# A hybrid encoder block on 8 cores: four moves of statistics and of the last stage's units

## The chip, the cores and the metric

The kernel runs on the 8 cores of one Trainium2 chip. Each core works on 1024 of the 8192 tokens and on no data of another core; the only overlap is a halo of 32 tokens ahead of its own. The metric is the device time of one execution in microseconds, that of the slowest core. Lower is better.

## The reference

One layer of an encoder with `D_MODEL` 2048, `D_FF` 5632, a convolution of width 31 and position blocks of 128:

```python
h = h + 0.5 * swiglu(rmsnorm(h, ffn1_norm), ffn1_w_gate, ffn1_w_up, ffn1_w_down)
n = rmsnorm(h, mix_norm); z = n @ w_in          # u_a, v_a, glu_a, glu_b, gate_a, gate_b
y_a = spatial_gating(u_a, v_a, sgu_ln_g, sgu_ln_b, sgu_w, sgu_b) @ w_a_proj
y_b = conformer_conv(glu_a, glu_b, dw_w, dw_b, conv_ln_g, conv_ln_b) @ w_b_proj
m = sigmoid(gate_a) * y_a + sigmoid(gate_b) * y_b
h = h + m @ w_out
h = h + 0.5 * swiglu(rmsnorm(h, ffn2_norm), ffn2_w_gate, ffn2_w_up, ffn2_w_down)
g = sigmoid(rmsnorm(h, ple_norm) @ w_ple_gate)
h = h + g * (p @ w_ple_proj)
return rmsnorm(h, final_norm)
```

`conformer_conv` is a gated linear unit, a causal depthwise convolution, a LayerNorm over the channels and a silu. `rmsnorm` divides by the root of the mean square over the 2048 channels plus 1e-6.

## The kernel before

Activations lie with channels on the 128 partitions: the residual stream `h` is 16 chunks (`dc`) of 128 channels by two halves, A and B, of 512 tokens each, f32. `xn` is its normalized bf16 copy. All weights come as 256-column tiles of 1 MB in bf16 through a ring of 6 slots, in one fixed order; GpSimd (POOL) issues them (L1276) and waits, in program order, until TensorE has finished with the slot. The input, the spill and reload of `h` and the output go through SyncE's queue. A matmul unit is 16 accumulating matmuls of 512 columns into one of 6 rotating PSUM banks; banks 6 and 7 are for statistics. TensorE (PE) runs the stages one after the other: first feed-forward (gate, up, down in three slices), mixer for A, mixer for B, output projection, second feed-forward, embedding stage (`ple`).

Every engine's program is written out in order, and each instruction waits on counting semaphores; `at(...)` gives the count of a named event.

**RMS statistics.** ScalarE (ACT) squares each chunk (L646), POOL adds the 16 squares up (`sums`, L1194), PE multiplies the sum by a matrix of 1/D in f32 (`stat`, L397), which sums over channels, ACT takes the root (`std`, L655), VectorE (DVE) the reciprocal (`recip`, L856) and then makes the 16 chunks of `xn` (L861). There are nine such steps: `f1` B, and A and B each for `mix`, `f2`, `ple` and `fin`. For `f1` A, PE adds the squares itself, chunk by chunk (L615), and the halo's statistics (`stat_h`, L405) stand right behind; on ACT, A's root stands behind the halo's square (L650).

**Where B's statistics stand.** In the first feed-forward PE starts with three tile pairs on A, then the same on the halo (`H`), then on B. `stat("f1", B)` stands behind A's gate 3. In the other stages `stat(s, B)` stands behind the first gate of A.

**Mixer.** Each pass ends with 8 steps `ga` (gate unit pair, projection pair on `ya`) and 8 steps on `yb`. DVE makes the convolution, POOL adds `y` and its square (L1211, L1214), and `conv_stats` (L485, L488) has two f32 matmuls behind the projection of step 5. ACT copies the mean (L793), DVE forms the variance (L1065), ACT takes the root (L795), DVE the reciprocal (L1067) and normalizes `y` (L1073, L1077), ACT writes `yb` with silu (L804), and PE waits for the last chunk of `yb` before the first projection on it.

**Embedding stage.** 32 units in the order A 0 to 7, B 0 to 7, A 8 to 15, B 8 to 15: 16 matmuls (`pg`) on `xn` and 2 (`pp`) on the embedding. ACT takes the sigmoid (L825), DVE multiplies and adds to `h` (L1144, L1147), ACT squares. `stat("fin", A)` stands behind B 9. DVE then writes A's outputs (`final`, L1134), three to four per unit, in the last five units, and B's 16 behind its reciprocal; SyncE sends them (L1316) through 8 output buffers.

## Time and profile before

| | |
|---|---|
| median of 2 runs | 3231.79 us (3231.18 to 3232.4) |
| profiled execution, its own time | 3259.95 us |
| its span (slowest core, 6) | 3258.4 us |
| spans of all cores | 3223.1 to 3258.4 us |
| PE busy | 3164.3 us, 97% |
| DVE, ACT, POOL busy | 36%, 16%, 12% |
| chain that ended last | PE 95%, DVE 2%, DMA 1%, POOL 1% |

The page describes the slowest core of one profiled execution. A matmul's duration contains its way through the array, so matmuls that follow each other overlap; the distance between two starts tells what one costs. In a timeline, a row is a run of like instructions with its start, its length, and in brackets how long the engine was idle before and what ended that.

### The profile page before, as it was taken

The page shows a single profiled execution, that of the slowest core. Times are in us where ns is not written, and L with a number is a line of the kernel's source. Part 1 is how long each engine was busy: PE and PEld are TensorE (multiplying, and loading weights), DVE is VectorE, ACT ScalarE, POOL GpSimd, SP SyncE. Part 2 cuts the span into 40 slices and gives each one's busy share as a digit, 9 for nine tenths or more (in the row PEclk, how much of TensorE's full clock was granted, in tenths as well). Part 3 has the DMA queues.
Part 4 walks back from the last instruction along what each step waited for, and adds up shares of the span by engine and source line. Part 5 has one row for each costly group of instructions (what it writes and reads, how often), then busy time and mean ns, then how long its engine had stood idle before and what let it go on. Part 6 is the DMA issues. An engine that isn't in the chain of part 4 may idle for free.

```text
span 3258.4 us, 42337 instructions; the slowest of 8 cores (3223.1 to 3258.4 us)
## 1 busy us (share of the span) xinstructions
PE 3164.3 (97%) x16838; PEld 1459.3 (45%) x16838; DVE 1173.9 (36%) x1689; ACT 515.2 (16%) x1055; POOL 406.0 (12%) x483
## 2 busy tenths in 40 slices
PE   4999999999999999999999999999999999999996
PEld 1444444444444444444444444444444444444442
DVE  2211210121115678852398863241111011210467
ACT  2100000000013432012352012120000000000232
POOL 2000000000013031110032110230000000000432
PEclk9999999999999889999999999999999999999998
DMA  8545544454447559989869989954454445453533
...
DMA packets 54850, 328.65 MB, mean 101 GB/s; under 512 B 7680, under 2 KB 7936, under 8 KB 18688
## 3 DMA queue, kind: packets, MB, share of 16 engines
...
q8 instruction: 137, 2.24, 0.3%
...
## 4 chain that ended last, share of the span: by engine, by line
PE 95%; DVE 2%; DMA 1%; POOL 1%; issue 1%; ACT 0%; SPq 0%; POOLq 0%; DVEq 0%; ACTq 0%
PE ps L391 91%; PE ps L478 3%; DMA hh<-xh 1%; POOL rs L1194 1%; DVE G L1134 1%; DVE rs L856 0%; PE ps L397 0%; DVE xn L861 0%; PE ps L549 0%; POOL rs L1211 0%; PE ps L485 0%; DVE h L925 0%; ACT sq L646 0%; PE ps L488 0%; DVE tmp L1144 0%
## 5 line engine op out<-in xcount | busy, mean ns | idle before, releaser
L391 PE MATMUL ps<-xn,ring 128*128 128x512 bf16 x8960 | 1984.9, 382 | 5.4 <-DVE xn L861 4.2
L391 PEld LDWEIGHTS ps<-xn,ring 128*128 128x128 bf16 x8960 | 878.4, 98 | 1074.9 <-issue 78.2
L391 PE MATMUL ps<-G,ring 128*128 128x512 bf16 (+1 forms) x4288 | 793.9, 346 | 0.0
L391 PEld LDWEIGHTS ps<-G,ring 128*128 128x128 bf16 x4288 | 368.1, 97 | 423.4 <-issue 1.1
L877 DVE TENSOR_TENSOR G<-tmp,ps 128x512 bf16<-128x512 f32 x176 | 121.0, 688 | 1068.6 <-PE ps L391 1068.6
L666 ACT ACTIVATE tmp<-ps 128x512 f32<-128x512 f32 x176 | 105.1, 597 | 1471.2 <-PE ps L391 1471.2
L925 DVE SCALAR_TENSOR_TENSOR h<-ps,h 128x512 f32<-128x512 f32 x192 | 132.5, 690 | 458.9 <-PE ps L391 458.9
L979 DVE SCALAR_TENSOR_TENSOR h<-xn,dww_sb,h 128x512 f32<-128x512 bf16 x300 | 225.8, 819 | 0.0
L979 DVE SCALAR_TENSOR_TENSOR h<-G,dww_sb,h 128x512 f32<-128x512 bf16 x300 | 222.5, 808 | 0.0
L1194 POOL TENSOR_TENSOR rs<-rs,sq 128x512 f32<-128x512 f32 x135 | 162.8, 1206 | 206.0 <-ACT sq L646 200.6
L646 ACT ACTIVATE sq<-h 128x512 bf16<-128x512 f32 x151 | 92.7, 627 | 231.1 <-DVE h L925 122.4
L1276 POOL DMA_DIRECT2D ring<-win x96 | 51.8, 541 | 542.7 <-PE ps L391 466.4
L391 PE MATMUL ps<-ring,xn 128*128 128x512 bf16 x512 | 113.2, 385 | 0.0
L391 PE MATMUL ps<-h,ring 128*128 128x512 bf16 x512 | 113.1, 379 | 0.0
L711 ACT ACTIVATE G<-ident,dww_sb 128x128 bf16<-128x128 bf16 x372 | 110.7, 387 | 2.6 <-PE ps L478 2.4
L774 ACT ACTIVATE tmp<-ps 128x512 f32<-128x512 f32 x64 | 37.8, 597 | 438.9 <-PE ps L391 438.8
L861 DVE SCALAR_TENSOR_TENSOR xn<-h,vecs_sb,rs 128x512 bf16<-128x512 f32 x128 | 103.6, 869 | 0.3
L478 PE MATMUL ps<-G 128*128 128x512 bf16 x372 | 91.1, 407 | 0.0
L1054 DVE TENSOR_TENSOR tmp<-tmp,ps 128x512 f32<-128x512 f32 x32 | 22.0, 688 | 160.7 <-PE ps L391 160.7
L391 PEld LDWEIGHTS ps<-ring,xn 128*128 128x128 bf16 x512 | 50.7, 99 | 62.3 <-issue 8.0
L391 PEld LDWEIGHTS ps<-h,ring 128*128 128x128 bf16 x512 | 50.1, 98 | 60.4
L1276 POOL DMA_DIRECT2D ring<-f1g x22 | 11.8, 535 | 447.7 <-PE ps L391 367.7
...
## 6 DMA issues: line engine op xcount, KB each, us to landing
ring<-win POOLq DMA_DIRECT2D x96, 1024.0 KB, 10.6
ring<-f1g POOLq DMA_DIRECT2D x22, 1024.0 KB, 10.0
ring<-f1u POOLq DMA_DIRECT2D x22, 1024.0 KB, 13.3
ring<-f2g POOLq DMA_DIRECT2D x22, 1024.0 KB, 9.3
ring<-f2u POOLq DMA_DIRECT2D x22, 1024.0 KB, 12.2
ring<-f1d POOLq DMA_DIRECT2D x16, 1024.0 KB, 9.8
ring<-wa POOLq DMA_DIRECT2D x16, 1024.0 KB, 10.0
ring<-wb POOLq DMA_DIRECT2D x16, 1024.0 KB, 10.3
```

What stands on the lines that cost most here:

```text
L391: ins = e.matmul(out, lhs(k), rhs(k), start=(first and k == 0), stop=(k == nk - 1), skip_group_check=True)
L478: ins = e.matmul(ps[:, b, :], dg[p][:, j, k - k0, :], zt[p][:, zi, 2 + k:2 + k + TN], start=(k == 0), stop=(k == CW - 1), skip_group_check ...
L646: e.activation(sq[:, i, :], h[:, x, dc, :], AF.Square).then_inc(sq_ok, ev(sq_ok, (s, x, dc)))
L666: e.activation(tmp[:, i, :], ps[:, banks.where[use], :], AF.Silu).then_inc(gate_ok, ev(gate_ok, use, [("bank", use)]))
L711: ins = e.activation(dg[p][:, j, k - k0, :], ident[:, :], AF.Identity, scale=dww[:, c, k:k + 1])
L774: e.activation(tmp[:, i, :], ps[:, banks.where[use], :], AF.Sigmoid).then_inc(gate_ok, ev(gate_ok, use, [("bank", use)]))
L861: e.scalar_tensor_tensor(xn[:, x, dc, :], h[:, x, dc, :], vecs[:, vi, dc:dc + 1], rs[:, x, :], ALU.mult, ALU.mult).then_inc(xn_ok, ev(xn_o ...
L877: e.tensor_tensor(gbuf[:, f % 16, x, :], tmp[:, tmps.where[gate], :], ps[:, banks.where[up], :], ALU.mult).then_inc(g_ok, ev(g_ok, (s, x, ...
L925: e.scalar_tensor_tensor(h[:, x, dc, :], ps[:, banks.where[use], :], 0.5, h[:, x, dc, :], ALU.mult, ALU.add).then_inc(h_ok, ev(h_ok, (s, i ...
L979: ins = e.scalar_tensor_tensor(R1[:, c, :], z[:, 2 + k:2 + k + TN], dww[:, c, k:k + 1], R1[:, c, :], ALU.mult, ALU.add)
L1194: e.tensor_tensor(rs[:, x, :], rs[:, x, :], sq[:, sqs.where.get((s, x, dc), 0), :], ALU.add).then_inc(sum_ok, ev(sum_ok, (s, x, dc), [("sq ...
L1276: e.dma_start(out=ring[:, t % NS, 0:nk_of(t) * 256], in_=wd[name][j]).then_inc(w_ld[t % NS], 16)
```

## The change

- **Start.** ACT takes A's root ahead of the wait for the halo and its square. `stat_h("f1")` moves behind A's gate 0 on PE. DVE no longer waits for the halo's load ahead of A's reciprocal. POOL issues the first weight tile when all four quarters of A have landed, not two.
- **`f1` B.** `stat`, root and reciprocal of B stand one gate later (gate 4, product 5), and 10 instead of 5 chunks of `xn` follow product 5.
- **Last square.** POOL adds squares 1 to 14 only (`sums` stops ahead of chunk 15). `stat` waits for that sum, does the f32 matmul, waits for square 15 and adds it by a bf16 matmul with `onesD`.
- **LayerNorm.** `conv_stats` moves from behind projection 5 to behind gate unit 6; on ACT the gate's two sigmoids go ahead of the mean's copy. The first unit on `yb` waits chunk by chunk.
- **Embedding stage.** New order: A 0 to 7, B 0 to 3, A 8 to 15, B 4 to 7, then B 8 to 15 for the first 256 tokens, then for the last 256: 40 units. `stat("fin", A)` stands behind B 5. In the half units PE adds B's squares itself, two units behind, into bank 7 or 6, each begun by POOL's sum of chunks 0 to 7. Root, reciprocal and outputs of B go by halves, the first half's from unit 34 on; A's outputs are spread over units 23 to 31. A one-column root ahead of the last square has its table loaded early. Outputs take 8 rotating buffers, 48 transfers in place of 32.

The diff, cut to its core (context is thinned, in the rewritten functions only the new lines stand):

```diff
@@ -129,10 +129,12 @@
 def ple_units():
-    for lo, hi in ((0, 8), (8, 16)):
-        for x in (A, B):
-            for dc in range(lo, hi):
-                yield x, dc
+    for x, d0, d1, lo, hi in ((A, 0, 8, 0, TN), (B, 0, 4, 0, TN), (A, 8, 16, 0, TN), (B, 4, 8, 0, TN),
+                              (B, 8, 16, 0, 256), (B, 8, 16, 256, TN)):
+        for dc in range(d0, d1):
+            yield x, dc, lo, hi
 def chunks_of(units):
@@ -393,9 +396,11 @@
 def stat(s, x):
-    e.wait_ge(sum_ok, at(sum_ok, (s, x, NDC - 1)))
-    e.matmul(ps[:, 6 + x, :], onesF[:, :], rs[:, x, :], start=True, stop=True,
-             skip_group_check=True).then_inc(mm_ok, ev(mm_ok, (s, "stat", x)))
+    e.wait_ge(sum_ok, at(sum_ok, (s, x, NDC - 2)))
+    e.matmul(ps[:, 6 + x, :], onesF[:, :], rs[:, x, :], start=True, stop=False, skip_group_check=True)
+    e.wait_ge(sq_ok, at(sq_ok, (s, x, NDC - 1)))
+    e.matmul(ps[:, 6 + x, :], onesD[:, :], sq[:, sqs.where.get((s, x, NDC - 1), 0), :], start=False, stop=True,
+             skip_group_check=True).then_inc(mm_ok, ev(mm_ok, (s, "stat", x), [("sq", (s, x, NDC - 1))]))
 def stat_h(s):
@@ -431,8 +436,10 @@
                 mm_ok, ev(mm_ok, use, [("w", t)]))
-            if i == 0 and x == A and kind == "gate" and f == (3 if s == "f1" else 0):
+            if i == 0 and x == A and kind == "gate" and f == (4 if s == "f1" else 0):
                 stat(s, B)
+            if s == "f1" and x == A and f == 0 and kind == "gate":
+                stat_h(s)
 for x, q in down_units(i, halo):
@@ -496,13 +503,17 @@
             NDC).then_inc(mm_ok, ev(mm_ok, use, [("w", t)]))
-def proj_mms(p, side, j, src):
+def proj_mms(p, side, j, src, first=False):
     t, wt = weight((p, "mixp", side, j))
...
         b = bank(use)
-        mms(ps[:, b, :], lambda k: wt[:, k, l * 128:(l + 1) * 128], lambda k: src[:, k, :],
-            NDC).then_inc(mm_ok, ev(mm_ok, use, [("w", t)]))
+        for k in range(NDC):
+            if first and l == 0:
+                e.wait_ge(yb_ok, at(yb_ok, (p, k)))
+            ins = e.matmul(ps[:, b, :], wt[:, k, l * 128:(l + 1) * 128], src[:, k, :], start=(k == 0),
+                           stop=(k == NDC - 1), skip_group_check=True)
+        ins.then_inc(mm_ok, ev(mm_ok, use, [("w", t)]))
 def glu(p, c):
@@ -563,17 +574,15 @@
         gate_mms(p, 0, n)
+        if n == 6:
+            conv_stats(p)
         if n == 0:
...
         proj_mms(p, 0, n, ya)
-        if n == 5:
-            conv_stats(p)
 gate_mms(p, 1, GB_ORDER[0])
...
     gate_mms(p, 1, GB_ORDER[n])
-    if n == 1:
-        e.wait_ge(yb_ok, at(yb_ok, (p, NDC - 1)))
-    proj_mms(p, 1, GB_ORDER[n - 1], yb[p])
+    proj_mms(p, 1, GB_ORDER[n - 1], yb[p], n == 1)
 proj_mms(p, 1, GB_ORDER[7], yb[p])
@@ -591,23 +600,42 @@
+    def quarter_stat(dc, lo):
+        e.wait_ge(sq_ok, at(sq_ok, ("fin", B, dc, lo)))
+        b = 7 if lo == 0 else 6
+        e.matmul(ps[:, b, 0:256], onesD[:, :], sq[:, sqs.where.get(("fin", B, dc, lo), 0), 0:256], start=False,
+                 stop=(dc == NDC - 1), skip_group_check=True).then_inc(
+            mm_ok, ev(mm_ok, ("fin", "qstat", dc, lo), [("sq", ("fin", B, dc, lo))]))
+    units = list(ple_units())
+    for n, (x, dc, lo, hi) in enumerate(units):
         t, wt = weight(("wpg", dc // 2))
...
+        use = ("pg", x, dc, lo)
         b = bank(use)
...
+        mms(ps[:, b, 0:hi - lo], lambda k: wt[:, k, l * 128:(l + 1) * 128], lambda k: xn[:, x, k, lo:hi],
             NDC, True, ("ple", x) if dc == 0 else None).then_inc(mm_ok, ev(mm_ok, use, [("w", t)]))
...
+        use = ("pp", x, dc, lo)
         b = bank(use)
...
+        mms(ps[:, b, 0:hi - lo], lambda k: wpp[:, k, dc * 128:(dc + 1) * 128],
+            lambda k: pTb[:, k, x * TN + lo:x * TN + hi], 2).then_inc(mm_ok, ev(mm_ok, use))
+        if (x, dc) == (B, 5):
             stat("fin", A)
...
+        if n == 25:
+            e.wait_ge(sum_ok, at(sum_ok, ("fin", B, 7)))
+            e.matmul(ps[:, 7, 0:256], onesF[:, :], rs[:, B, 0:256], start=True, stop=False,
+                     skip_group_check=True)
+            e.wait_ge(std_ok, at(std_ok, ("fin", A)))
+            e.matmul(ps[:, 6, 0:256], onesF[:, :], rs[:, B, 256:TN], start=True, stop=False,
+                     skip_group_check=True)
+        if n > 25:
+            quarter_stat(units[n - 2][1], units[n - 2][2])
+    quarter_stat(NDC - 2, 256)
+    quarter_stat(NDC - 1, 256)
 e.wait_ge(consts_ok, 4)
@@ -616,7 +644,6 @@
                            [("sq", ("f1", A, dc))]))
-stat_h("f1")
 ffn("f1", "mix")
@@ -686,7 +713,7 @@
         square(s, B, dc)
-if s == "f1" and i == 0 and x == A and 2 * j + fl == 3:
+if s == "f1" and i == 0 and x == A and 2 * j + fl == 4:
     std(s, B)
@@ -788,14 +815,14 @@
         e.wait_ge(ya_ok, at(ya_ok, (p, NDC - 1)))
+    for dm in (2 * n, 2 * n + 1):
+        gate_sigmoid(p, 0, dm)
     if n == 6:
...
             std_ok, ev(std_ok, (p, "conv")))
-    for dm in (2 * n, 2 * n + 1):
-        gate_sigmoid(p, 0, dm)
 for c in y_done[p]:
@@ -817,30 +844,45 @@
 def ple():
+    def fin_square(x, dc, lo, hi):
+        e.wait_ge(h_ok, at(h_ok, ("ple", x, dc, lo)))
+        if x == A or dc < 8:
+            square("fin", x, dc)
+            return
+        i = sq_take(("fin", B, dc, lo))
+        e.activation(sq[:, i, 0:256], h[:, B, dc, lo:hi], AF.Square).then_inc(
+            sq_ok, ev(sq_ok, ("fin", B, dc, lo)))
+    def quarter_std(lo):
+        e.wait_ge(mm_ok, at(mm_ok, ("fin", "qstat", NDC - 1, lo)))
+        e.activation(rs[:, B, lo:lo + 256], ps[:, 7 if lo == 0 else 6, 0:256], AF.Sqrt, bias=EPS).then_inc(
+            std_ok, ev(std_ok, ("fin", B, lo)))
     units = list(ple_units())
...
+    for n, (x, dc, lo, hi) in enumerate(units):
+        use = ("pg", x, dc, lo)
         i = tmp_take(use)
...
+        e.activation(tmp[:, i, 0:hi - lo], ps[:, banks.where[use], 0:hi - lo], AF.Sigmoid).then_inc(
             gate_ok, ev(gate_ok, use, [("bank", use)]))
...
+            fin_square(*units[n - 1])
+        if n == 22:
             std("fin", A)
...
+        if n == 34:
+            quarter_std(0)
+    e.activation(rstdh[:, 0:1], rstdh[:, 0:1], AF.Sqrt, bias=EPS)
+    fin_square(*units[-1])
+    quarter_std(256)
 for dc in range(NDC):
...
     square("f1", A, dc)
+std("f1", A)
 e.wait_ge(xh_ld, 16)
@@ -896,11 +938,9 @@
 if i == 0 and x == A and s == "f1":
-    if f == 4:
+    if f == 5:
         recip(s, B)
         xns(s, vi, B, 0, 6)
-    if f == 5:
-        xns(s, vi, B, 6, 11)
 elif i == 0 and x == A and j < 2:
@@ -908,7 +948,7 @@
         if i == 0 and x == A and f == (5 if s == "f1" else 3):
-            xns(s, vi, B, 11 if s == "f1" else 15, 16)
+            xns(s, vi, B, 6 if s == "f1" else 15, 16)
 nb = 0
@@ -1125,35 +1165,49 @@
+def final(x, d0, d1, lo, hi):
+    e.wait_ge(rstd_ok, at(rstd_ok, ("fin", x, lo)))
+    for dc in range(d0, d1):
+        use = ("out", x, dc, lo)
+        i, freed = ots.take(use)
+        if freed:
+            e.wait_ge(freed[0], 16 * freed[1])
+        e.scalar_tensor_tensor(outs[:, i, 0:hi - lo], h[:, x, dc, lo:hi], vecs[:, V_FIN, dc:dc + 1],
+                               rs[:, x, lo:hi], ALU.mult, ALU.mult).then_inc(o_ok, ev(o_ok, use))
+def fin_recip(x, lo, hi):
+    e.wait_ge(std_ok, at(std_ok, ("fin", A) if x == A else ("fin", B, lo)))
+    e.reciprocal(rs[:, x, lo:hi], rs[:, x, lo:hi]).then_inc(rstd_ok, ev(rstd_ok, ("fin", x, lo)))
 def ple():
...
+    for n, (x, dc, lo, hi) in enumerate(ple_units()):
+        gate, use = ("pg", x, dc, lo), ("pp", x, dc, lo)
         i = tmps.where[gate]
+        w = hi - lo
         e.wait_ge(gate_ok, at(gate_ok, gate))
...
+        e.tensor_tensor(tmp[:, i, 0:w], tmp[:, i, 0:w], ps[:, banks.where[use], 0:w], ALU.mult).then_inc(
+            pg_ok, ev(pg_ok, (x, dc, lo), [("bank", use)]))
+        e.wait_ge(pg_ok, at(pg_ok, (x, dc, lo)))
+        e.tensor_tensor(h[:, x, dc, lo:hi], h[:, x, dc, lo:hi], tmp[:, i, 0:w], ALU.add).then_inc(
+            h_ok, ev(h_ok, ("ple", x, dc, lo), [("tmp", gate)]))
         if n < 6:
...
+        if n == 22:
+            fin_recip(A, 0, TN)
+        if n == 23:
+            final(A, 0, 3, 0, TN)
+        if 24 <= n < 29:
+            final(A, 2 * n - 45, 2 * n - 43, 0, TN)
+        if 29 <= n < 32:
+            final(A, n - 16, n - 15, 0, TN)
+        if n == 34:
+            fin_recip(B, 0, 256)
+        if n >= 35:
+            final(B, 3 * n - 105, NDC if n == 39 else 3 * n - 102, 0, 256)
+    fin_recip(B, 256, TN)
+    final(B, 0, NDC, 256, TN)
 e.memset(ones1[:, :], 1.0).then_inc(consts_ok, 1)
@@ -1162,7 +1216,6 @@
 e.wait_ge(vecs_ld, 16)
-e.wait_ge(xh_ld, 16)
 e.wait_ge(ident_ok, 1)
@@ -1184,7 +1237,7 @@
 def sums(s, x, lo, hi):
-    for dc in range(lo, hi):
+    for dc in range(lo, min(hi, NDC - 1)):
         if dc:
@@ -1226,7 +1279,7 @@
                 channel_multiplier=1).then_inc(ident_ok, 1)
-e.wait_ge(x_ld[A][1], 16)
+e.wait_ge(x_ld[A][3], 16)
 for t, (name, j) in enumerate(order):
@@ -1274,9 +1327,9 @@
         e.dma_start(out=ring[:, t % NS, 0:nk_of(t) * 256], in_=wd[name][j]).then_inc(w_ld[t % NS], 16)
-    sums("fin", B, 2, 8)
+    sums("fin", B, 2, 4)
     sums("fin", A, 8, NDC)
-    sums("fin", B, 8, NDC)
+    sums("fin", B, 4, 8)
 def sp_prog(e):
@@ -1309,13 +1362,15 @@
     back(B, 3)
-    for x in (A, B):
+    for x, lo, hi in ((A, 0, TN), (B, 0, 256), (B, 256, TN)):
         for dc in range(NDC):
-            n = x * NDC + dc
-            e.wait_ge(o_ok, at(o_ok, (x, dc)))
-            e.dma_start(out=oTv[:, dc, x * TN:(x + 1) * TN], in_=outs[:, n % 8, :]).then_inc(o_out[n % 8], 16)
+            use = ("out", x, dc, lo)
+            i = ots.where.get(use, 0)
+            e.wait_ge(o_ok, at(o_ok, use))
+            e.dma_start(out=oTv[:, dc, x * TN + lo:x * TN + hi], in_=outs[:, i, 0:hi - lo]).then_inc(
+                o_out[i], 16 * ev(o_out[i], use, [("out", use)]))
     for i in range(8):
-        e.wait_ge(o_out[i], 64)
+        e.wait_ge(o_out[i], 96)
 def z_view(p, c):
```

## Rows read from the trace of the kernel before

**Rows 1.** Spans and granted clocks of the cores, two of eight.
```profile
core 1: 3230.7 us, clock 0.992
core 6: 3258.4 us, clock 0.983
```

**Rows 2.** Who waited for whom: us in total, times, longest us.
```profile
PE ps L485 <- POOL rs L1211: 10.3, 2, 5.3
```

**Rows 3.** Timeline, start: start us, us, engine, line, operation [idle before].
```profile
42.99 0.63 ACT L650 ACTIVATE sq<-hh 128x512 bf16<-128x512 f32 x1 [12.72 <-DMA hh<-xh]
...
47.66 10.69 DVE L861 SCALAR_TENSOR_TENSOR xn<-h,vecs_sb,rs 128x512 bf16<-128x512 f32 x16
...
48.56 32.52 PE L391 MATMUL ps<-xn,ring 128*128 128x512 bf16 x112 [4.21 <-DVE xn L861]
...
84.57 1.20 PE L397 MATMUL ps<-rs,onesF 128*128 128x512 f32 x2 [3.49 <-POOL rs L1194]
...
104.46 4.96 PE L391 MATMUL ps<-xnh,ring 128*128 128x32 bf16 x192
...
109.26 1.02 PE L391 MATMUL ps<-xn,ring 128*128 128x512 bf16 x4
```

**Rows 4.** DMA issues at 14.0 and 58.9 us, last us to landing.
```profile
ring<-f1g POOLq DMA_DIRECT2D x1, 1024.0 KB, 17.9
...
ring<-f1u POOLq DMA_DIRECT2D x1, 1024.0 KB, 21.9
```

**Rows 5.** A stretch: length, engines' busy us, clock, DMA share, GB/s.
```profile
75.00:80.00 5.00, 5.00 (x25) 2.24 (x23) 0.69 (x1) 3.31 (x6) 4.43 (x5) 1.00 0.49 86
```

**Rows 6.** Timeline ahead of the mixer.
```profile
1035.60 0.63 ACT L646 ACTIVATE sq<-h 128x512 bf16<-128x512 f32 x1 [3.95 <-DVE h L925]
...
1037.73 2.02 PE L397 MATMUL ps<-rs,onesF 128*128 128x512 f32 x2 [4.78 <-POOL rs L1194]
...
1039.55 4.42 PE L391 MATMUL ps<-xn,ring 128*128 128x512 bf16 x16
```

**Rows 7.** Timeline around the convolution's statistics, first pass.
```profile
1434.09 1.26 POOL L1211 TENSOR_TENSOR rs<-rs,h 128x512 f32<-128x512 f32 x1
...
1435.49 2.05 PE L485 MATMUL ps<-rs,onesF 128*128 128x512 f32 x2 [5.31 <-POOL rs L1211]
...
1439.04 7.81 PE L391 MATMUL ps<-xn,ring 128*128 128x512 bf16 x32
...
1446.69 7.07 PE L391 MATMUL ps<-h,ring 128*128 128x512 bf16 x32
...
1475.09 1.52 ACT L804 ACTIVATE G<-h,vecs_sb 128x512 bf16<-128x512 f32 x2 [0.89 <-DVE h L1077]
...
1481.22 7.07 PE L391 MATMUL ps<-G,ring 128*128 128x512 bf16 x32
```

**Rows 8.** Timeline of the embedding stage: start, last unit, outputs.
```profile
3104.17 1.10 PE L397 MATMUL ps<-rs,onesF 128*128 128x512 f32 x2 [1.51 <-POOL rs L1194]
...
3226.39 0.59 PE L391 MATMUL ps<-Cc,G 128*128 128x512 bf16 x2
...
3242.60 10.69 DVE L1134 SCALAR_TENSOR_TENSOR G<-h,vecs_sb,rs 128x512 f32<-128x512 f32 x16 [0.17 <-DVE rs L856]
```

**Rows 9.** Groups by line: count, busy us, mean ns, idle before.
```profile
L877 DVE TENSOR_TENSOR G<-tmp,ps 128x512 bf16<-128x512 f32 x176 | 121.0, 688 | 1068.6 <-PE ps L391 1068.6
L856 DVE RECIPROCAL rs<-rs 128x512 f32<-128x512 f32 x10 | 33.5, 3349 | 46.9 <-ACT rs L655 46.8
L655 ACT ACT_TABLE_LOAD x6 | 7.7, 1283 | 15.6 <-PE ps L397 15.6
L888 DVE TENSOR_TENSOR G<-tmph,ps 128x64 bf16<-128x64 f32 x22 | 4.8, 221 | 24.0 <-ACT tmph L679 24.0
```

**Rows 10.** DMA queue of the outputs, 3242 us to the end: packets, MB, share.
```profile
q1 hardware_dynamic: 2304, 4.20, 79.8%
```

**Rows 11.** A stretch of core 6, columns as in rows 5.
```profile
1060.00:1200.00 140.00, 140.00 (x824) 62.62 (x823) 99.74 (x148) 58.74 (x193) 23.19 (x21) 0.81 0.55 83
```

More of the change, by code:

```diff
@@ L274, in build_nc @@
     dgs = Slots("dg", 3, marks)
+    ots = Slots("out", 8, marks)
     vecs_ld = sem("vecs_ld")
@@ L840, in act_prog @@
             square("f1", A, dc)
+        std("f1", A)
         e.wait_ge(xh_ld, 16)
         square_h("f1")
-        std("f1", A)
         std_h("f1")
@@ L1186, in sums @@
         def sums(s, x, lo, hi):
-            for dc in range(lo, hi):
+            for dc in range(lo, min(hi, NDC - 1)):
                 if dc:
@@ L1325, in build_nc @@
     progs = (pe_prog, act_prog, dve_prog, pool_prog, sp_prog)
-    rings = (banks, tmps, tmphs, sqs, zts, dgs)
+    rings = (banks, tmps, tmphs, sqs, zts, dgs, ots)
     for _ in range(2):
```

38 lines of the change are left out of this document (removed).

## The prediction

> **What bounds the kernel now.** I read the spans and clocks of all cores first. Core 1 needs 3230.7 us at a granted clock of 0.992, core 6 needs 3258.4 us at 0.983 [rows 1]. The page is of core 6: 0.009 of 3258 us is 29 us, about the whole difference, so core 6 is slow by its clock and not by its program. TensorE (PE) is in use nearly without a break, so what can be won is the time in which it waits, the half-rate matmuls behind a wait, and the two ends, where it has nothing yet or nothing any more. The view of who waited for whom gives the two waits ahead of the conv statistics, 10.3 us in all [rows 2]. The timelines give the others with their surroundings: the start, where nothing runs on xn before 48.56 us [rows 3]; the root of half B at 84.57 us with a wait of 3.49 us [rows 3]; the same root ahead of the mixer, 4.78 us [rows 6]; ahead of the embedding stage, 1.51 us [rows 8]; and the end, in which the last gate units finish at about 3226.8 us and the span at 3258.4 us, 31.6 us later [rows 8].
>
> A wait costs more than its length. Matmuls of 512 columns follow each other at 0.216 us (160 from 1446.69 to 1481.22 us), but the 32 behind the conv wait need 7.65 us instead of 6.9, and the two statistics ahead of them take 3.55 us from 1435.49 to 1439.04 [rows 7], where the two together need 1.7 at full rate.
>
> **1. Start.** Before, A's root waits on ACT behind the square of the halo (42.99 us), which waits for the halo's load; then come the reciprocal, the xn products 0.66 us apart, and the first gate ends behind the last of them (47.66 + 10.69), near 58.9 us [rows 3]. Now the root depends on A alone. POOL also holds the first two weight loads back until all of A is there, so A need not share the DMA engines; 4.2 MB took all of them 13.1 us at the output [rows 10], and from 6 us on that is near 20 us; root and reciprocal end near 27 us, the 16 xn near 38 us. But the first gate tile is then issued at 21 us, and such a tile took 17.9 us [rows 4]: 39 us. Gate 0 ends near 45 us; the halo's statistics, queued behind it on PE, find the halo there (its bytes are behind A's on the same queue, which is now free earlier). What is late next is weights. The DMA engines were full up to about 77.5 us (from 75 to 80 us their mean share is still 0.49, after it none) [rows 5], and the change moves no byte away, so the third "up" tile still lands at 58.9 + 21.9 = 80.8 us [rows 4]. PE gets through up 0 and unit 1 by 55 us, waits for the second pair of tiles to about 66 us, and has gate 4 done at 80.5 us. B's statistics now stand there, one gate later; POOL's 14 adds (1.3 us each from 59 us on) are ready by 78 us. Up 4 begins at 81.6 us. Before it began at 109.26 less 5.0 for the halo units and less three groups of 3.45 us, 93.9 us [rows 3]: 12.3 us won. B's xn are issued later against PE now; the last of ten comes about 0.5 us late. **11.8 us won**; bounds: 4, if the weights slip by the 7 us by which their issue is held back, and 16, if only POOL's adds (78 us) bound it.
>
> **2. Last square by TensorE.** Each statistics step now waits for POOL's sum up to square 14, does the f32 matmul, and adds square 15 by a bf16 matmul of 0.22 us. Ahead of the mixer the square ends at 1036.23 us and PE went on at 1039.55 us [rows 6]; now it would at 1036.7: **2.8 us**, bounds 0 and 4.8. PE's wait for the late square stays, about 3.3 us, and so does some half rate. Ahead of the embedding stage the last add (1.16 us) and its hand-over go: 1.3 us. Where nothing waited, 0.2 us is added (four times), and a 0.5 us wait goes at one. Net of both **1.2 us**, bounds -1 and 2.5. The slot of the last square is now freed by PE instead of POOL; ACT needs it four squares later, behind the statistics in every stage, so nothing queues there.
>
> **3. Conv statistics one gate later**, in each of two mixer passes. POOL's last add of y starts at 1434.09 and takes 1.26 us [rows 7], the last add of squares is done near 1436.5 us. PE, which began to wait at 1435.49 - 5.31 = 1430.2 us, now first does 32 gate matmuls to 1437.1 us, so its wait goes. From 1430.2 to 1439.04 are 8.8 us, of which 1.7 remain, and 0.75 us of half rate go too: 7.9 us. The other pass waited 10.3 - 5.3 = 5.0 us [rows 2] and gives, with the same 2.6 beside the wait, 7.6. **15.5 us.** What covers it: y's normalization (DVE) and its silu (ACT) must be done when the first projection on yb starts. Before, the last silu ended near 1476.6 and PE was there at 1481.22 us [rows 7]. ACT now does both gate sigmoids ahead of the mean's copy, which starts 0.6 us later than before (1438.2). But DVE then meets its products when their matmuls are done and no longer waits between: subtract, square root and reciprocal to 1446.1, normalization of 2, two products, of 8, two products, of 6, to 1468.3; last silu 1470. PE is there at 1438.9 + 34.5 = 1473.4 us. Margin 3.4 us, and the new wait per chunk lets PE start before the last. Bounds 12 and 16.
>
> **4. Embedding stage.** The columns to multiply are the same, but the last 8 units of B become 16 half units of 18 matmuls with 256 columns each. The trace has 512 columns at 0.216 us and 32 at 4.96/192 = 0.026 us [rows 3], so 256 lie between; I take half, 0.108 us, as the columns and not the weight load bound both. PE gains two f32 half statistics (0.9 us) and 14 small ones inside the stage (1.5 us), 0.2 us for A's square, and I allow 0.5 us where DVE runs behind with A's outputs: last unit at 3229.9 instead of 3226.8 us.
>
> The tail behind it: sigmoid 0.4, DVE backlog 1.9 (per half unit: two operations of 0.42, between 0.22 for 64 columns and 0.69 for 512 [rows 9], and three outputs of 0.40, against PE's 2.05 us; the two table loads of 1.28 us [rows 9] around the first half's root put it 2 us behind and it can't catch up), the two operations 0.95, square 0.5, quarter sum 0.5, root 0.5 (table loaded ahead), reciprocal of 256 columns 1.75 (half of 3.35 for 512 [rows 9] and a little) with its hand-over 1.9, 16 outputs of 256 columns. One of 512 came every 10.69/16 = 0.66 us [rows 8]; half is 0.33, and I add 0.07 as the part that doesn't shrink: 0.40, 6.4 us. Then landing and end: 5.1 us before, with 79.8% of all DMA time taken by outputs [rows 10]; I take 3.5 with half the bytes. Sum 16.5 us, end at 3246.4 us instead of 3258.4: **12.0 us**, bounds 6 and 14. The lower bound is that a packet of 1 KB costs what one of 2 KB does: 2304 packets in 13.1 us of all engines [rows 10], so half as many bytes in as many packets need the same, and the last half's outputs end 6 us later.
> On that the Trainium skill, "DMA: Bandwidth & Descriptors", Specifications, says that transfers from 512 B on run at line rate; by it the time halves with the bytes and the term is 12 us, by equal cost per packet 6. No row here has 1 KB.
> The Trainium skill, "VectorE: DVE Perf Modes", on the TRN2 errata, says SBUF operations pay a fixed latency per instruction, so that small tiles pay it often; that speaks against halves. In the sum it is the 0.07 us per output above.
>
> **Sum.** 11.8 + 2.8 + 1.2 + 15.5 + 12.0 = 43.3 us. Against the profiled execution (3258.4 us span and 1.55 us around it, 3259.95) that is 3216.7 us; the median of the runs, 3231.8 us, is 28 us lower and agrees with core 1, so the forecast is 3188.5 us.
>
> **Rivals.** (a) The start wins only 4 us, as the weights are issued 7 us later and nothing fills the gap: for it, the DMA engines are full to 78 us; against it, A has them alone until then. 3197 us, 0.17. (b) Outputs cost per packet: 3195 us, 0.12. (c) yb late: the DVE chain takes over 3.4 us longer, for instance by meeting POOL on the way; the two passes give back up to 3 us each: 3195 us, 0.07. (d) The change does less than it says at the roots, since PE still waits for the last square at half rate: terms 2 are 0, 3193 us, within the range. (e) Slower than before: 256-column matmuls don't overlap and cost their own duration; one of 512 lasts 0.59 - 0.22 = 0.37 us [rows 8], one of 256 then 0.27. 288 of them at 0.164 us more are 47 us: 3236 us. It decides from 0.26 us per matmul on. Against it the narrow ones already follow at 0.026 us. 0.01. (f) The granted clock of 0.81 that core 6 had from 1060 to 1200 us [rows 11] comes in timed runs too: 3188.5 + 28 = 3217 us, 0.03; against it, the median before lies at core 1's time.
>
> **Numbers.** The forecast with (d) has 0.60; its own range is 3180 to 3200. With (a) to (c) on one side and a start bound by POOL's adds alone (4 us more) on the other, and with (f) at 3217 us left out, 8 in 10 lie in 3175 to 3204 us. 2% is 65 us, about what a measurement can tell from no change; no case comes near either bound, (e) crosses to the slower side inside it: faster 0.01, same 0.98, slower 0.01.
>
> **What would show it.** First xn matmul near 39 us, a PE wait for DMA at the second tile pair, up 4 at 81 us; no wait of PE ahead of the conv statistics and none ahead of the first wb projection; a wait near 3.3 us ahead of the mixer; 18 half matmuls in 1.95 us; last unit to end 16.5 us. Wrong would be a first gate ahead of 35 or behind 45 us, PE idle between half units, or outputs more than 0.5 us apart.

## The result, and the profile after

The changed kernel takes 3199.1 us (seven executions, 3198.1 to 3199.7) beside 3231 to 3236 us before; the ratio to before is 0.986, with a 95% interval of 0.982 to 0.990. Against a threshold of 2% it is no change; by the interval it is faster. The forecast was 3188.5 us and its range 3175 to 3204 us: the time is inside, 10.6 us above the forecast.

Executions in which one die ran at a much lower granted clock are left out of every ratio and of every time below, which is the median of the others. Of before's seven remaining times, three stand at 3258 to 3261 us, the time of core 6 in [rows 1], so 0.986 flatters the change; in a later series (e9) none does, and there the ratio is 0.9891 (0.9873 to 0.9909), 35.5 us. The profiled execution of the changed kernel took 3198.11 us. Its slowest core, 7, needs 3196.3 us at a granted clock of 0.996 (the others 3192.0 to 3195.7 us at 0.991 to 0.997). Who waited for whom on core 7's TensorE (us in total, times, longest us):

```profile
PE ps L394 <- DMA ring<-f1u: 24.3, 2, 19.7
...
PE ps L606 <- ACT sq L853: 3.1, 3, 1.8
PE ps L630 <- POOL rs L1247: 2.5, 1, 2.5
PE ps L402 <- ACT sq L673: 2.1, 1, 2.1
PE ps L394 <- DVE xn L903: 0.5, 2, 0.3
```

The 10.3 us ahead of the convolution's statistics [rows 2] are gone from the list. New are L630, the half statistics; L606, the last squares of the half units; and L402, the wait for the last square that the forecast left standing. The first line is the start.

To compare like with like I cut the span at three rows that both kernels have: B's first gate of the first feed-forward (the first matmul on `xn` behind those on `xnh`), and the first and last `pp` matmul of the embedding stage (tile `Cc`). Core 1 of before is beside core 7 of after, both the slowest at a clock above 0.99:

| us | before, core 1 | after, core 7 | won | forecast |
|---|---|---|---|---|
| start to B's first gate | 109.9 | 100.7 | 9.2 | 11.8 |
| from there to the embedding stage | 2968.4 | 2950.1 | 18.3 | 2.8 + 1.2 + 15.5 = 19.5 |
| first to last `pp` | 121.5 | 129.3 | -7.8 | -3.1 |
| from there to the end | 30.9 | 16.2 | 14.7 | 15.1 |
| sum | 3230.7 | 3196.3 | 34.4 | 43.3 |

Two rows missed, the first and the third; in both TensorE has a wait that was not forecast.

**Start**, timeline of TensorE (start us, us, engine, line, operation, [idle before]), then the first "up" tile and the second pair of weight tiles in POOL's timeline, then of the first 100 us the busy share of the DMA engines (in tenths, 40 slices of 2.5 us) and their issues (count, KB each, median us to landing):

```profile
43.40 6.32 PE L394 MATMUL ps<-xn,ring 128*128 128x512 bf16 x16 [19.68 <-DMA ring<-f1u]
49.55 0.56 PE L410 MATMUL ps<-sq,onesD 128*128 128x32 bf16 x16
...
65.06 19.55 PE L394 MATMUL ps<-xn,ring 128*128 128x512 bf16 x80 [4.58 <-DMA ring<-f1u]
84.45 1.02 PE L400 MATMUL ps<-rs,onesF 128*128 128x512 f32 x2
...
85.52 10.52 PE L394 MATMUL ps<-xn,ring 128*128 128x512 bf16 x48
```

```profile
21.78 0.54 POOL L1329 DMA_DIRECT2D ring<-f1u  x1
44.16 0.53 POOL L1329 DMA_DIRECT2D ring<-f1g  x1 [21.84 <-DMA h<-xT]
```

```profile
DMA  1699999929999999999999999999992000000000
...
ring<-f1g POOLq DMA_DIRECT2D x3, 1024.0 KB, 15.1
ring<-f1u POOLq DMA_DIRECT2D x3, 1024.0 KB, 21.4
```

The first "up" tile, issued at 21.78 us, lands 21.4 us later, at 43.2, and only then does the first *gate* start (on the eight cores at 41.5 to 43.7 us), although the gate's own tile, issued at 21.20 us, had been there since 21.20 + 15.0 = 36.2 us. The DMA engines are full from 5 to 75 us but for the slice from 20 to 22.5 us, where A has landed and the first weights are only being issued. The wait of 3.49 us ahead of B's statistics [rows 3] is gone.

**Ahead of the mixer** (answers to [rows 6]) and **around the convolution's statistics** (to [rows 7]):

```profile
1025.47 1.10 PE L400 MATMUL ps<-rs,onesF 128*128 128x512 f32 x2 [0.20 <-POOL rs L1247]
1028.69 0.59 PE L402 MATMUL ps<-sq,onesD 128*128 128x512 bf16 x1 [2.12 <-ACT sq L673]
```

```profile
1392.98 7.07 PE L394 MATMUL ps<-xn,ring 128*128 128x512 bf16 x32
1399.89 1.02 PE L492 MATMUL ps<-rs,onesF 128*128 128x512 f32 x2
1400.75 1.02 PE L495 MATMUL ps<-rs,onesF 128*128 128x512 f32 x2
...
1422.33 13.98 PE L394 MATMUL ps<-xn,ring 128*128 128x512 bf16 x64
1436.14 4.05 PE L514 MATMUL ps<-G,ring 128*128 128x512 bf16 x18
```

The f32 matmul now runs while the last square is still made; the wait for the square stays. Both statistics of the convolution follow the gate at full rate (0.86 us from start to start), and so does the first projection on `yb` at 1436.14 us, with no wait in brackets.

**Embedding stage**, where the half units begin, TensorE's rows and those that explain its wait:

```profile
3139.98 0.60 ACT L682 ACTIVATE rs<-ps 128x512 f32<-128x512 f32 x1
3140.68 3.35 DVE L1180 RECIPROCAL rs<-rs 128x512 f32<-128x512 f32 x1
...
3141.42 1.28 ACT L866 ACT_TABLE_LOAD   x1 [0.84 <-PE ps L394]
...
3142.72 0.60 ACT L866 ACTIVATE tmp<-ps 128x512 f32<-128x512 f32 x1
...
3143.95 0.63 DVE L1190 TENSOR_TENSOR tmp<-tmp,ps 128x512 f32<-128x512 f32 x1
...
3144.68 1.06 DVE L1193 TENSOR_TENSOR h<-h,tmp 128x512 f32<-128x512 f32 x1
...
3145.66 2.96 DVE L1175 SCALAR_TENSOR_TENSOR G<-h,vecs_sb,rs 128x512 f32<-128x512 f32 x3
3145.89 0.63 ACT L673 ACTIVATE sq<-h 128x512 bf16<-128x512 f32 x1 [1.78 <-DVE h L1193]
...
3146.72 1.35 POOL L1247 TENSOR_TENSOR rs<-rs,sq 128x512 f32<-128x512 f32 x1 [1.53 <-ACT sq L673]
...
3148.22 1.19 PE L630 MATMUL ps<-rs,onesF 128*128 128x256 f32 x2 [2.51 <-POOL rs L1247]
...
3149.20 1.06 PE L633 MATMUL ps<-rs,onesF 128*128 128x256 f32 x2
...
3150.06 2.68 PE L394 MATMUL ps<-xn,ring 128*128 128x256 bf16 x16
...
3152.90 1.91 PE L394 MATMUL ps<-xn,ring 128*128 128x256 bf16 x16
```

The rows follow B's unit 7, whose square is the last that the sum needs. ACT has taken A's root and must load the sigmoid's table again (1.28 us), so the sigmoid starts at 3142.72 us. DVE, busy with A's reciprocal (3.35 us from 3140.68 us on), starts the product at 3143.95 us, 1.23 us behind the sigmoid's start where unit 6 had 0.77. Then come the addition, the square and POOL's sum, and PE waits 2.5 us for it. Behind the wait it runs slow: 16 matmuls in 2.68 us against 1.91 in the next unit, at a granted clock of 0.82 from 3145 to 3150 us. That does not follow every time. Core 5 of the same execution waits as long, keeps a granted clock of 1.00, and its stage is 127.6 us in place of 129.3:

```profile
3145.55 0.67 PE L630 MATMUL ps<-rs,onesF 128*128 128x256 f32 x2 [2.52 <-POOL rs L1247]
...
3146.49 1.91 PE L394 MATMUL ps<-xn,ring 128*128 128x256 bf16 x16
```

**The end** (answers to [rows 8] and [rows 10]), and DMA from 3184 to 3197 us:

```profile
3183.53 0.27 PE L606 MATMUL ps<-sq,onesD 128*128 128x256 bf16 x1 [1.78 <-ACT sq L853]
...
3184.38 1.75 DVE L1180 RECIPROCAL rs<-rs 128x256 f32<-128x256 f32 x1
3186.31 6.44 DVE L1175 SCALAR_TENSOR_TENSOR G<-h,vecs_sb,rs 128x256 f32<-128x256 f32 x16 [0.17 <-DVE rs L1180]
```

```profile
q1 hardware_dynamic: 2880, 2.62, 59.8%
```

### The profile page after: what moved, and what is told of

The parts are those of the page before. It is cut to its first block, busy times and chain, and to the rows that moved or that the text cites. A ratio compares the mean times of both kernels' runs of the same rounds, so it can differ in the third digit from the quotient of the medians.

```text
span 3196.3 us, 42866 instructions; the slowest of 8 cores (3192.0 to 3196.3 us)
## 1 busy us (share of the span) xinstructions
PE 3132.4 (98%) x17008; PEld 1469.4 (46%) x17008; DVE 1171.6 (37%) x1722; ACT 519.6 (16%) x1075; POOL 385.3 (12%) x467
## 4 chain that ended last, share of the span: by engine, by line
PE 95%; DVE 1%; DMA 1%; SPq 1%; issue 1%; ACT 0%; POOL 0%; POOLq 0%; DVEq 0%; ACTq 0%
PE ps L394 85%; PE ps L514 7%; PE ps L485 3%; DMA h<-xT 1%; DMA ring<-f1u 1%; DVE xn L903 1%; SPq L1341 0%; DVE G L1175 0%; PE ps L560 0%; PE ps L400 0%; DVE rs L1180 0%; SPq L1338 0%; DVE rs L898 0%; SPq L1339 0%; DVE h L965 0%
## 5 line engine op out<-in xcount | busy, mean ns | idle before, releaser
L394 PE MATMUL ps<-xn,ring 128*128 128x512 bf16 (+1 forms) x8832 | 1913.0, 377 | 24.8 <-DMA ring<-f1u 24.3
L394 PEld LDWEIGHTS ps<-xn,ring 128*128 128x128 bf16 x8832 | 862.4, 98 | 1033.6 <-issue 38.5
L394 PE MATMUL ps<-G,ring 128*128 128x512 bf16 (+1 forms) x4032 | 737.5, 344 | 0.0
L394 PEld LDWEIGHTS ps<-G,ring 128*128 128x128 bf16 x4032 | 343.0, 97 | 393.0 <-issue 0.7
L1247 POOL TENSOR_TENSOR rs<-rs,sq 128x512 f32<-128x512 f32 x119 | 143.0, 1202 | 175.8 <-ACT sq L673 170.8
L485 PE MATMUL ps<-G 128*128 128x512 bf16 x372 | 82.4, 378 | 0.0
## 6 DMA issues: line engine op xcount, KB each, us to landing
ring<-win POOLq DMA_DIRECT2D x96, 1024.0 KB, 10.6
ring<-f1g POOLq DMA_DIRECT2D x22, 1024.0 KB, 10.3
ring<-f1d POOLq DMA_DIRECT2D x16, 1024.0 KB, 10.6
```

The costliest lines, as they stand in the source:

```text
L394: ins = e.matmul(out, lhs(k), rhs(k), start=(first and k == 0), stop=(k == nk - 1), skip_group_check=True)
L485: ins = e.matmul(ps[:, b, :], dg[p][:, j, k - k0, :], zt[p][:, zi, 2 + k:2 + k + TN], start=(k == 0), stop=(k == CW - 1), skip_group_check ...
L1247: e.tensor_tensor(rs[:, x, :], rs[:, x, :], sq[:, sqs.where.get((s, x, dc), 0), :], ALU.add).then_inc(sum_ok, ev(sum_ok, (s, x, dc), [("sq ...
```

## The experiments

A first overview. The last three columns are of the profiled execution. "Gate B" is the start of B's first gate, the mean over the cores; the stage is from first to last `pp` and the tail from there to the end, each the median over the cores. Before has 106.9, 121.5 and 31.1 us on the same measure.

| kernel | time, us | ratio to before (95%) | gate B | stage | tail |
|---|---|---|---|---|---|
| changed kernel | 3199.1 | 0.986 (0.982 to 0.990) | 99.5 | 129.3 | 16.4 |
| *first chip* e1, the same | 3214.3 | 0.990 (0.988 to 0.992) | 100.2 | 128.9 | 16.4 |
| e2 up tile asked for late | 3217.7 | 0.991 (0.988 to 0.993) | 95.7 | 129.8 | 16.3 |
| e3 half statistics one unit later | 3211.0 | 0.989 (0.987 to 0.991) | 100.1 | 127.3 | 16.4 |
| e4 both | 3208.3 | 0.988 (0.986 to 0.990) | 95.4 | 127.3 | 16.3 |
| *second chip* e5 conv move undone | 3215.8 | 0.993 (0.988 to 0.998) | 101.3 | 129.4 | 16.3 |
| e6 last square undone | 3203.1 | 0.987 (0.980 to 0.994) | 101.9 | 127.5 | 16.5 |
| e7 start undone | 3206.1 | 0.988 (0.978 to 0.997) | 101.3 | 129.3 | 16.4 |
| e8 first weights 6 us earlier | 3202.2 | 0.987 (0.973 to 1.000) | 100.8 | 129.4 | 16.4 |
| *third chip* e9, the changed kernel | 3200.3 | 0.989 (0.987 to 0.991) | 101.2 | 129.3 | 16.2 |
| e10, e4 again | 3193.0, 3193.7, 3212.8, 3215.8 | 0.990 (0.986 to 0.994) | 95.7 | 127.3 | 16.3 |
| e11 second pair earlier too | 3197.5 | 0.988 (0.987 to 0.990) | 100.5 | 127.3 | 16.3 |
| *last* e12 embedding stage undone | 3205.3 | 0.991 (0.989 to 0.993) | 101.0 | 121.7 | 28.4 |

The first chip took 3246 us for the kernel before, its die 0 at a granted clock near 0.989; kernels are compared inside a group only. On the second chip the kernel before took 3232.4 us at its lowest (3231.2 in the first series), so its four kernels, e5 to e8, are compared with the changed kernel's 3199.1, though that ran on another chip.

**e1, the yardstick of the first chip.** No edit.

> The changed kernel again, beside the kernel before and the three that follow, as the yardstick for them. Expected: 3199 us, 33 us below the kernel before where that shows about 3232 us. Its profile should again show PE waiting about 19.7 us and 4.6 us for first-layer weight tiles and 2.5 us ahead of the first half statistics.

The 15 us above the first series are the middle stretch of the cores with the lower mean clock: 2965.6 us on core 2 (0.989), 2948.4 on core 4 (0.997).

**e2, the wait for the up tile.**

```diff
                     tg, wg = weight((s, "g", j))
-                    tu, wu = weight((s, "u", j))
...
-                        for kind, t, wt in (("gate", tg, wg), ("up", tu, wu)):
+                        for kind in ("gate", "up"):
+                            t, wt = (tg, wg) if kind == "gate" else weight((s, "u", j))
```

> Edit: in the feed-forwards PE waits for the up tile of a pair ahead of the up matmuls, not together with the gate tile ahead of the gate. Theory P (the start lost its 4 us because PE waits for both tiles of a pair before the first gate): gate 0 starts at about 36 us in place of 43.4, gate 2 at about 59.3 in place of 65.1, and up 2 at 64.9 us when its tile lands, so 3.5 us less in all, about 3195.5 us. Theory D (the DMA engines bound the start, whatever PE waits for first): less than 0.5 us, as the second pair's up tile lands no earlier.

Timeline of core 3 of this kernel:

```profile
36.41 6.11 PE L394 MATMUL ps<-xn,ring 128*128 128x512 bf16 x16 [12.40 <-DVE xn L904]
...
43.74 11.42 PE L394 MATMUL ps<-xn,ring 128*128 128x512 bf16 x48 [0.83 <-DMA ring<-f1u]
59.27 4.92 PE L394 MATMUL ps<-xn,ring 128*128 128x512 bf16 x16 [4.11 <-DMA ring<-f1g]
65.78 14.84 PE L394 MATMUL ps<-xn,ring 128*128 128x512 bf16 x64 [1.58 <-DMA ring<-f1u]
...
81.53 10.52 PE L394 MATMUL ps<-xn,ring 128*128 128x512 bf16 x48
```

The gates now run under the landing of the up tiles, and up 4 starts at 81.53 us: the prediction had 81.6. Gate B is 4.5 us earlier on the mean of eight cores. The times don't settle it on this chip: 3211.1 us in the profiled execution beside e1's 3214.7, but 3217.7 and 3220.8 in the two others, above e1's 3213.8 to 3218.7. So e2 alone shows the mechanism and not a gain in time; e4 and e10 do better.

**e3, the half statistics.** They move from unit 25 to 26, and the first quarter square behind them to unit 27.

```diff
-                if n == 25:
+                if n == 26:
...
-                if n > 25:
+                if n == 27:
+                    quarter_stat(units[24][1], units[24][2])
+                if n > 26:
```

> Edit: the two f32 matmuls that start the half statistics stand behind unit 26 instead of 25, and the first two quarter squares are both added behind unit 27. Theory W (the new wait for POOL's sum of chunk 7 of B costs 2.5 us and 1.8 us of half rate behind it): the sum is there at about the time that PE gets to unit 27, about 3 us less. Theory V (VectorE is behind with A's reciprocal and outputs and holds PE up anyway): the wait only moves to the quarter squares, 0 to 1 us less.

```profile
PE ps L606 <- ACT sq L855: 4.0, 4, 1.8
...
PE ps L630 <- POOL rs L1249: 0.6, 1, 0.6
```

The wait falls from 2.5 to 0.6 us, and 0.9 comes back at a quarter square: on core 1 DVE makes three of A's outputs (2.96 us from 3160.55 us on) ahead of the product of the first half unit. The matmuls behind run at full rate (16 in 1.91 us) on that core, and all eight stages are 127.3 to 127.7 us. That is 2.0 us less than 129.3, but only 0.3 us less than the 127.6 of a core whose clock stayed up behind the wait: most of the gain is the half rate that no longer comes. The times, 3207.5 to 3214.5 us, overlap with e1's.

**e4, both.** The two edits together.

> Both edits, of the gate tile and of the half statistics. The start and the embedding stage are 3000 us apart and should add up: P and W 6.5 us less than the changed kernel, about 3192.5 us; D and V at most 1.5 us less.

6.0 us less than e1 (3207.3 to 3208.3 beside 3213.8 to 3218.7), gate B at 95.4 and the stage at 127.3 us.

**e5, the convolution's statistics back** behind projection 5, and the mean's copy ahead of the sigmoids.

```diff
                     gate_mms(p, 0, n)
-                    if n == 6:
-                        conv_stats(p)
...
                     proj_mms(p, 0, n, ya)
+                    if n == 5:
+                        conv_stats(p)
```

> Edit: the convolution's statistics back behind projection 5, and the mean's copy and root ahead of the two gate sigmoids on ScalarE; the wait per chunk of yb stays. Theory C (the move saves the wait and the half rate behind it in both passes): 15 us more than the changed kernel, about 3214 us. Rival: the saving comes from elsewhere in the mixer and only the bare waits count: 10 us more.

```profile
PE ps L492 <- POOL rs L1264: 10.0, 2, 5.0
```

16.7 us more than the changed kernel's first series; the middle stretch has 14.6 of them (median over the cores, 2964.6 against 2950.0). The forecast's term was 15.5.

**e6, the last square back on POOL.**

```diff
-            e.wait_ge(sum_ok, at(sum_ok, (s, x, NDC - 2)))
-            e.matmul(ps[:, 6 + x, :], onesF[:, :], rs[:, x, :], start=True, stop=False, skip_group_check=True)
-            e.wait_ge(sq_ok, at(sq_ok, (s, x, NDC - 1)))
...
+            e.wait_ge(sum_ok, at(sum_ok, (s, x, NDC - 1)))
+            e.matmul(ps[:, 6 + x, :], onesF[:, :], rs[:, x, :], start=True, stop=True,
...
-            for dc in range(lo, min(hi, NDC - 1)):
+            for dc in range(lo, hi):
```

> Edit: POOL adds all 16 squares again, the statistics are one f32 matmul; the half units of the embedding stage stay as changed. Theory S (the last square by TensorE gains where PE waits, ahead of the mixer 2.8 us and ahead of the embedding stage 1.2 us, and costs 0.2 us at four places): 3 to 4 us more than the changed kernel, about 3202.5 us. Rival: PE still waits for the late square and stays at half rate, so nothing is gained: 0 us.

```profile
PE ps L400 <- POOL rs L1245: 7.1, 4, 4.8
```

4.0 us more; the wait of 4.78 us ahead of the mixer is back, and the middle stretch is 4.6 us longer (medians, 2954.6 against 2950.0). The two terms were 2.8 + 1.2. The stage of 127.5 us is not this edit's doing: on five of the eight cores the matmuls behind the same 2.5 us wait stayed at full rate, on the other three the stage is 129.1 us.

**e7, the start undone**: A's root behind the halo's square on ACT, `stat_h` ahead of the feed-forward, DVE's wait for the halo, B's statistics behind gate 3, POOL's first weights behind two quarters of A.

```diff
+        e.wait_ge(xh_ld, 16)
         square_h("f1")
+        std("f1", A)
...
-                            if i == 0 and x == A and kind == "gate" and f == (4 if s == "f1" else 0):
+                            if i == 0 and x == A and kind == "gate" and f == (3 if s == "f1" else 0):
...
-        e.wait_ge(x_ld[A][3], 16)
+        e.wait_ge(x_ld[A][1], 16)
```

> Edit: the start as before (halo's square ahead of A's root, halo statistics ahead of the feed-forward, B's statistics behind gate 3, first weights behind two quarters of A). Theory: 8 us more than the changed kernel on the slow cores, about 3207 us. Rival: the cores whose halo arrived early in the kernel before (36 us in place of 43) gain little, so 3 us.

Three executions: 3200.3, 3206.1 and 3208.7 us. The spread is the finding. Core 7 of its profile:

```profile
39.09 0.63 ACT L676 ACTIVATE sq<-hh 128x512 bf16<-128x512 f32 x1 [11.25 <-DMA hh<-xh]
```

In this profile the halo's square starts between 35 and 40 us, core by core, and gate B lies between 99.2 and 105.3 us; in the profile of before its square starts between 35.7 and 43.8, and gate B lies between 102.7 and 110.0 us. The old start hangs on the landing of 256 KB among the 16 MB of the first 100 us, and the changed one does not: its gate B lies between 96.7 and 101.2 in its first profile. So the start is worth 1 to 10 us, by execution. On the mean of the cores this profile shows nothing of it (101.3 us, e9 has 101.2); only its slowest core is late, 105.3 against 102.1.

**e8, the first pair of weights behind A's second quarter again**, one line (`x_ld[A][3]` to `x_ld[A][1]`), everything else as changed.

> Edit: of the start, only POOL's wait goes back: the first weight pair is issued when two quarters of A are there. Theory H (holding the weights back costs time): the first pair lands at 37 us in place of 43, up 0 starts some 5 us earlier and the kernel is 4 us faster, about 3195 us. Theory B (the DMA engines are full and the order only decides who comes late): A and the halo land 8 us later, B behind them, and the second pair, which waits for two quarters of B, 2 us later; 0 to 2 us slower.

```profile
15.41 0.57 POOL L1329 DMA_DIRECT2D ring<-f1g  x1 [12.85 <-DMA h<-xT]
```

The slowest core, 1, issues 5.8 us earlier and still starts its first gate at 43.30 us, the changed kernel's time. The seven others start it at 33.3 to 41.0 us (the mean of all eight is 37.3 against 42.6), but nothing comes of it: PE then waits for the second pair to 62.1 to 68.4 us, where the changed kernel waited to 60.1 to 66.3, and gate B is at 100.8 on the mean. The kernel takes 3200.8 to 3202.4 us, no faster and by the medians 3 us slower. In the changed kernel the DMA engines are full nearly throughout (its row above), so an earlier pair has little but the bytes of later transfers to take.

**e9, the yardstick of the third chip.**

> The changed kernel once more, as the yardstick of this chip for the two kernels beside it. On an undisturbed chip it should give the 3199 us it gave first, with B's first gate at 97 to 101 us and 129.3 us from the first to the last product of the embedding stage.

3199.4 to 3200.3 us, as expected.

**e10, both mends again.**

> Both mends again (the up tile asked for only when its first product is next; the half statistics one unit later), on this chip beside the changed kernel. If the two waits of the trace are what the forecast missed, the start gives 4.4 us and the embedding stage 2.0 us: 6.4 us less than the changed kernel, 3193 us, B's first gate near 95.5 us on the mean of the cores and 127.3 us from first to last product. The rival says that the 6.0 us of the first chip came from the clock there; then the median stands within 2 us of the changed kernel's although the trace shows the earlier gate.

Two executions gave 3193.0 and 3193.7 us. In the two others, one pair of neighbouring cores (2 and 3, then 4 and 5) had a granted clock of 0.987 to 0.988 and needed 3209.6 to 3213.9 us, while the other six stayed below 3194.6. So the ratio doesn't separate e10 from e9. The profiled cores do: 3186.1 to 3191.2 us against 3192.4 to 3197.5, gate B is 5.5 us earlier and the stage 2.0 us shorter. With e4 this is the version that beats both kernels: 6 to 7 us below the changed one.

**e11, the second pair of tiles earlier too**: `e.wait_ge(x_ld[B][1], 16)` becomes `x_ld[B][0]` at t = 2.

> As the kernel with both mends, and POOL issues the second pair of weight tiles of the start when the first quarter of B has landed, not the second. Theory D (the DMA engines are full from about 6 to 77 us, so an earlier issue of one transfer takes its bytes from another): the second pair lands earlier by less than it is issued earlier, B's later quarters land later, and B's statistics, which need B's squares, eat what is won; 3193 us plus or minus 2. The rival (the issue time bounds the tile): the second pair is there 3 to 7 us earlier, PE's wait for it goes, B's first gate is at 91 to 93 us and the median near 3189 us.

```profile
28.18 0.53 POOL L1332 DMA_DIRECT2D ring<-f1g  x1 [5.38 <-DMA h<-xT]
...
64.89 0.53 POOL L1332 DMA_DIRECT2D ring<-f1g  x1 [35.66 <-DMA h<-xT]
```

```profile
76.30 5.88 PE L394 MATMUL ps<-xn,ring 128*128 128x512 bf16 x16 [7.07 <-DMA ring<-f1g]
84.13 1.86 PE L400 MATMUL ps<-rs,onesF 128*128 128x512 f32 x2 [1.95 <-POOL rs L1250]
```

The second pair is issued at 28 us in place of 45, and PE's wait for it shrinks to 0.6 us. But the third pair waits for B's second quarter, and that now lands at 64.9 us (in e10 POOL could issue at 59.6): PE waits 7.1 us for it, and 1.95 for B's squares. 3197.5 us, 4 more than e10. Of the two theories both miss: the time is above the 3193 plus or minus 2 of the one, but it is the mechanism of that one, bytes taken from a neighbour, that acts.

**e12, the embedding stage undone** alone: 32 full units, the old order, outputs of 512 tokens, the last square still by PE.

```diff
-    for x, d0, d1, lo, hi in ((A, 0, 8, 0, TN), (B, 0, 4, 0, TN), (A, 8, 16, 0, TN), (B, 4, 8, 0, TN),
-                              (B, 8, 16, 0, 256), (B, 8, 16, 256, TN)):
...
+    for lo, hi in ((0, 8), (8, 16)):
+        for x in (A, B):
+            for dc in range(lo, hi):
+                yield x, dc
```

> The changed kernel with its embedding stage undone alone: 32 full units in the old order, A's and B's last LayerNorm with its sums as before, outputs of 512 tokens; only the last square is still added by TensorE there too. By the traces of before and after, first to last product should take 121.5 us again instead of 129.3, and the tail behind it 31.0 less the one addition of POOL that goes (1.2 us) = 29.8 us instead of 16.3. Theory H (the halves cost PE 7.8 us and give 13.5 to 14.7 behind it, so the edit is worth 5.7 to 7): 3205 to 3206 us against 3199.5 for the changed kernel. The forecast as it was written (12.0 us, of which the last square's share is about 1.1) says 3210 us. A rival, that the halves give their whole tail's gain since the stage's length comes from elsewhere (the last squares by TensorE, which stay here): stage 129, tail 30, 3213 us.

```profile
3175.15 0.59 PE L391 MATMUL ps<-Cc,G 128*128 128x512 bf16 x2
3180.82 2.05 PE L397 MATMUL ps<-rs,onesF 128*128 128x512 f32 x2 [5.08 <-POOL rs L1196]
```

3205.3 us, 5.0 more than e9 and 6.2 more than the first series. The stage is 121.7 us and the tail 28.4: the new order and the halves cost PE 7.6 us and give 12.1 behind it. The tail is 1.4 us shorter than I had expected, and by the rows it is the last square's doing. In the kernel before, the f32 matmul starts 8.6 us behind the last `pp`, here 5.7 us behind it, so that it runs while the last square is made:

```profile
3234.95 2.04 PE L397 MATMUL ps<-rs,onesF 128*128 128x512 f32 x2 [7.96 <-POOL rs L1194]
```

That edit takes POOL's addition (1.2 us) and the f32 matmul off the chain.

## Why the prediction was right or wrong

**The sum.** 34.4 us in place of 43.3 by the two slowest undisturbed cores. The step from the profiled execution to the runs (the 28 us of core 6 are clock) held: the changed kernel's time is 1.8 us above its span, with no core below 0.991.

**1. Start: the step that failed.** "The first gate tile is then issued at 21 us, and such a tile took 17.9 us: 39 us. Gate 0 ends near 45 us." The gate tile landed sooner than that (36.2 us), but the program asks for `weight(g)` and `weight(u)` ahead of the gate, and both waits stand in the unit's two first lines. So PE took the landing of the up tile (43.2 us) as its start. The same reading made gate 2 start before the second up tile; it started with it, at 65.06 us, and the 16 matmuls behind that wait ran slow (80 took 19.4 us from start to start; 17.3 at 0.216 us each). Up 4 began at 85.5 instead of 81.6 us. e2 changes this alone and gets 81.5. Root (23.82 us), reciprocal and the 16 `xn` (to 38.7 us), the halo without a wait, the second wait to 65 us and B's `xn` 0.5 us late were as worked out. The rest of the gap is on the other side. The 11.8 us were read from core 6 of before, whose halo's square started at 42.99 us; on core 4 of the same execution it started at 35.70. So part of the 11.8 us is not in every execution (e7).

Rival (a) gave the start 4 us because the weights are issued 7 us later and nothing fills the gap. There is such a gap, one slice of 2.5 us, but issuing the weights earlier made the kernel no faster (e8), so that was not why the start gave less.

**2. Last square.** 2.8 + 1.2 us forecast; 4.0 by undoing it (e6). The wait for the square stayed where the forecast had it, with 2.1 us in place of 3.3. Rival (d), no gain at the roots, falls. In e12's tail the edit is worth 2.6 us, more than the addition and its hand-over.

**3. Convolution.** 15.5 us forecast, 14.6 in the middle stretch and 16.7 in the time by e5. No wait for `yb` at 1436.14 us: the last pair of silus starts at 1430.01 us and takes 1.5. Rival (c) falls.

**4. Embedding stage: the second step that failed.** The term was 12.0; the rows give 14.7 - 7.8 = 6.9 us, and 12.1 - 7.6 = 4.5 by e12, where the last square's 2.6 us of the tail are in both kernels (by the times 5.0 to 6.2). The tail was right in nearly every part: 16.2 us against 16.5, outputs 0.40 us apart, reciprocal 1.75, DMA and end 3.5. What failed is "I allow 0.5 us where DVE runs behind with A's outputs": it has no wait of PE for POOL's sum of B's squares 0 to 7. Without the 0.5 us the stage should be 2.6 us longer, and it was 7.8. Of the 5.2 us between, 2.5 are that wait, and 1.7 the half rate behind it (two f32 pairs in 1.84 us from start to start where I had 0.9, and 2.5 instead of 1.75 us for 16 matmuls), which core 5 was spared. Of the 1.0 us left, 0.3 is a wait for one quarter square and about 0.4, by an estimate, the halves themselves (two half units take 3.94 us where a full one takes 3.89); the rest I didn't trace. "PE idle between half units" was one of the signs of being wrong, and it came.

Why the sum is late is read from the rows, and no run tests it link by link. The table load puts B's sigmoid 7 off by 1.28 us, and A's reciprocal puts the product behind it off by about 0.5 more (1.23 against 0.77 us behind the sigmoid's start). Without both, by that estimate, some 0.8 us of wait would be left, because sigmoid, product, addition, square and POOL's sum take longer than the two half units that cover them. The prediction has table loads only around the first half's root, and A's reciprocal nowhere in the stage's sum. e3 puts the matmuls one unit later and takes back 2.0 us.

Rival (b), outputs cost per packet, falls: 2880 packets took 59.8% of 16 engines in 13 us, 0.043 us each, against 79.8% in 16.4 us for 2304, 0.091 us each [rows 10]. A packet of half the bytes took half the time. That is what the Trainium skill, "DMA: Bandwidth & Descriptors", Specifications, says of transfers from 512 B on, and the trace agrees.

Rival (e) falls: 16 matmuls of 256 columns take 1.91 us, 0.109 us from one to the next. The Trainium skill, "VectorE: DVE Perf Modes", TRN2 errata, says that SBUF operations pay a fixed latency each; the trace agrees: an output of 256 columns takes 0.40 us where half of 0.66 is 0.33. That is small beside what the halves give.

Rival (f), the clock, did not decide this result, but it is real: three of before's times stand where core 6 stood, one further execution of the changed kernel, beside e9's others, took 3260.6 us with cores 4 and 5 at 0.974 and 0.969, and e10 shows a smaller form of it twice.
